# Where in a stream of expert weights the two experts with a second block stand: positions 11 and 19 instead of 4 and 5

**Trace summary.** The page is one execution under the profiler, slowest core; times in us unless marked ns, Lnnn a source line. Parts: engine busy times, 40 slices in busy tenths (PEclk is TensorE's granted clock), DMA queues, the critical chain, the costliest instruction groups (busy, mean ns, idle before and its releaser), DMA issues.

```text
span 2167.9 us, 19420 instructions
## 1 busy us (share of the span) xinstructions
PE 1983.9 (92%) x7638; PEld 1017.5 (47%) x7638; DVE 832.7 (38%) x1379; ACT 313.7 (14%) x604; POOL 153.5 (7%) x190
## 2 busy tenths in 40 slices
PE   7999999999999999999999999999949987788771
PEld 3444545544444555444444445554435554445441
DVE  0374637341387345445341002522353322222224
ACT  0011211130310232000150112321210000000000
POOL 0000022000000000001000000000001111111110
PEclk9999999999999999999999999999969999988996
DMA  6475745244125434867123221142259999999986
GB/s 245 180 271 213 236 140 179 100 141 152 57 67 211 151 134 150 335 216 278 39 78 97 68 69 59 58 164 103 113 206 415 367 419 420 421 420 418 415 366 249
DMA packets 117558, 456.44 MB, mean 211 GB/s; under 512 B 21046, under 2 KB 21404, under 8 KB 77148
## 3 DMA queue, kind: packets, MB, share of 16 engines
q1 hardware_dynamic: 87612, 312.19, 37.7%
q0 software_dynamic: 24288, 118.31, 14.8%
q10 hardware_dynamic: 5568, 24.69, 3.0%
HBM read 448.78 MB, written 26.28 MB: 219 GB/s over the span
## 4 chain that ended last, share of the span: by engine, by line
PE 78%; SPq 15%; DMA 3%; DVE 2%; issue 1%; ACT 1%; ACTq 0%; DVEq 0%; POOLq 0%
PE bank L971 40%; PE bank L974 15%; SPq L598 14%; PE bank L1002 6%; PE bank L1163 4%; PE bank L793 3%; PE bank L1174 2%; DMA RW<-in_w_up 1%; DMA RW<-ys_d 1%; PE bank L839 1%; PE bank L866 1%; PE bank L1084 1%; PE bank L826 1%; DMA RH<-in_x 1%; PE bank L808 1%
## 5 line engine op out<-in xcount | busy, mean ns | idle before, releaser
L971 PE MATMUL bank<-RW,RX 128*128 128x512 f32 (+1 forms) x1536 | 630.9, 567 | 5.5 <-ACT RA L1231 3.0
L971 PEld LDWEIGHTS bank<-RW,RX 128*128 128x128 f32 x1536 | 278.5, 190 | 328.7 <-issue 327.2
L974 PE MATMUL bank<-RX,RW 128*128 128x512 f32 x768 | 337.7, 593 | 1.6 <-ACT RA L1231 1.3
L1660 DVE SCALAR_TENSOR_TENSOR RG<-RG,ccol 128x2048 f32<-128x2048 f32 x90 | 212.4, 2360 | 126.0 <-DMA RG<-in_w_mod 120.4
L971 PE MATMUL bank<-RW,RM 128*128 128x512 f32 x576 | 249.9, 593 | 1.6 <-PE bank L971 1.3
L974 PEld LDWEIGHTS bank<-RX,RW 128*128 128x128 f32 x768 | 143.6, 191 | 168.4 <-issue 166.8
L971 PEld LDWEIGHTS bank<-RW,RM 128*128 128x128 f32 x576 | 108.4, 190 | 138.0 <-issue 137.3
L2404 DVE TENSOR_TENSOR RA<-RA,bank 128x128 f32<-128x128 f32 x34 | 9.8, 287 | 332.8 <-ACT RA L1619 332.8
L1231 ACT ACTIVATE RA<-bank 128x512 f32<-128x512 f32 (+3 forms) x167 | 83.1, 537 | 297.6 <-PE bank L793 82.5
L721 POOL DMA_DIRECT2D RG<-in_w_mod x96 | 51.4, 536 | 884.2 <-DVE RG L1660 535.2
L1163 PE MATMUL bank<-RW,RG 128*64 128x256 f32 x640 | 77.5, 398 | 21.6 <-DMA RW<-in_w_up 21.6
(11 more groups left out here) (259 smaller groups left out, 1637.9 us busy)
## 6 DMA issues: line engine op xcount, KB each, us to landing
RG<-in_w_mod POOLq DMA_DIRECT2D x96, 1024.0 KB, 5.2
RW<-in_w_in SPq DMA_DIRECT2D x72, 1024.0 KB, 5.1
RW<-in_w_out SPq DMA_DIRECT2D x24, 1024.0 KB, 5.4
RX<-in_w_gate SPq DMA_DIRECT2D x19, 1024.0 KB
RX<-in_w_up SPq DMA_DIRECT2D x19, 1024.0 KB
RW<-in_w_gate SPq DMA_DIRECT2D x19, 1024.0 KB
RW<-in_w_up SPq DMA_DIRECT2D x19, 1024.0 KB
RM<-in_w_down SPq DMA_DIRECT2D x18, 1024.0 KB
```

The costliest lines, as they stand in the source:

```text
L971: ins = nc.tensor.matmul(banks[j][:, 0:width], act[:, ka, j * P:(j + 1) * P], W[:, s, kt % 4, 0:width], start=kt == 0, stop=kt == kk - 1)
L974: ins = nc.tensor.matmul(banks[j][:, :], W[:, s, kt % 4, j * P:(j + 1) * P], act[:, kt, :], start=kt == 0, stop=kt == kk - 1)
L1660: st.do(v.scalar_tensor_tensor(out=dst, in0=x, scalar=sc, in1=y, op0=op0, op1=op1), s, n)
```

**Old kernel.**

- median of three runs: 2168.41 us
- the profiled execution: 2169.68 us
- its span: 2167.9 us
- TensorE busy over the span: 1983.9 us, 92%
- weight loads of TensorE: 1017.5 us, 47%
- VectorE, ScalarE, GpSimd busy: 38%, 14%, 7%
- HBM: 448.78 MB read, 26.28 MB written
- the queue of SP and ScalarE (q1): 312.19 MB, 37.7% of 16 engines' span
- chain that ended last, largest shares: PE 78%, SP's queue 15%, DMA 3%

**Computes.**

```
g_idx   = argmax(h @ w_group + b_group)                  # one of 4 groups
top 2   of the 8 experts of that group, by h @ w_route + b_route
act     = silu(xb @ w_gate[e]) * (xb @ w_up[e])          # 2048 -> 256
ys      = act @ w_down[e]                                # 256 -> 2048
out[t]  = sum over the token's two experts of weight * ys
```

**Patch.** The order in which the table's columns are streamed is now a list of its own, `STREAM`. The columns 3 and 4, those of the two experts with a second block, are taken out and put in again at positions 10 and 18; the other columns keep their order. Columns 5 to 11 so come at positions 3 to 9, columns 12 to 18 at 11 to 17, and from position 19 on position and column are the same number again. `BLOCKS` pairs positions with these columns, and SP loads the expert's number from the column that stands at the position.

```
+TWIN_AT = (10, 18)
...
+        STREAM = [e for e in range(NE) if not KEPT <= e < KEPT + TWINS]
+        for k in range(TWINS):
+            STREAM.insert(TWIN_AT[k], KEPT + k)
         BLOCKS = []
-        for pos in range(NE):
-            BLOCKS.append((pos, pos))
-            if KEPT <= pos < KEPT + TWINS:
-                BLOCKS.append((pos, NE + pos - KEPT))
+        for pos, col in enumerate(STREAM):
+            BLOCKS.append((pos, col))
+            if KEPT <= col < KEPT + TWINS:
+                BLOCKS.append((pos, NE + col - KEPT))
...
-                    expert_at[0] = sp.value_load(permi[0:1, n // 6:n // 6 + 1], min_val=0, max_val=NE - 1)
+                    col = STREAM[n // 6]
+                    expert_at[0] = sp.value_load(permi[0:1, col:col + 1], min_val=0, max_val=NE - 1)
```

**After the run.** The edit hardly moved the run time (-0.29%).

The changed kernel takes 2162.01 us, the median of 10 runs (2159.81 to 2164.81), against 2168.79 us for the kernel before (10 runs, 2165.68 to 2171.53). The ratio is 0.9971 with a 95% interval of 0.9962 to 0.998: 6.8 us or 0.3% less, clear of no change. The forecast was 2162.7, a gain of 5.7 us.

What follows compares the result with a forecast made beforehand. The prediction took the DMA engines' weight stream in the expert phase as the bound. Closing the hole saves 5.7 us, all other terms 0: 2168.41 - 5.7 = 2162.7 us (2164.0 from the profiled 2169.68), range 2159.0 to 2168.0.

Steps and rivals of the forecast that it cites:

- What bounds: Expert phase, about 1630 to 2100 us: DMA engines are the busy side; moving the last piece's landing moves the end.
- The hole goes: DMA idle at 1681 to 1690 us disappears, the queue never empty from 1615 us; gain taken as 5.7 us.
- Which engine counts: At the stream's end the engine landing last sets the time: its gap 5.5 us, the mean of all 6.6.
- Where the waiting begins: TensorE's first wait for a weight comes at position 5 to 8, between 1673 and 1720 us.
- The prediction's two lines: Position p's start at 12.3 us each from 1649.08, and its weights' arrival at 16.68 us each; they meet at 5.4.
- The pause at the new places: At positions 10 and 18 the next slot takes 18.5 us, covered by issued pieces, so 0 cost at each.
- The early engines may run dry: At positions 10 and 18 the early half may run dry for a moment, costing nothing since they don't land last.
- Not at the end: Neither second block's delay reaches the last positions: 13 experts follow position 18, with 57 us of slack.
- Gap worth less: Rival: the gap at 1681 to 1690 us is worth only 2.0 to 4.3 us, 2165.3 us; chance 0.14.
- The clock: Rival: TensorE's last block runs at the lower clock, gain shrinks to 4.2 us, 2164.2 us; chance 0.09.
- The hole twice: Rival: pauses at positions 10 and 18 each leave 7 us empty, 8.3 us slower, 2176.7 us; chance 0.05.
- No effect: Rival: positions 3 and 4 are not what pauses SP, so the change does nothing, 2168.4 us; chance 0.02.

Runs made afterwards that it cites:

- hole: Changed kernel with one wait more: SP issues piece 150 only when the down product of position 24 is done; 2168.86 us, ratio 1.0003 against the kernel before.
- first_stays: Against the kernel before, only one second block moved, to position 18, the first staying at position 3; 2163.25 us, ratio 0.9976.

**Why the prediction was right.**

- *What bounds.* The stage is bound by the stream of weights, and moving the last landing moved the end: the last up piece is used 6.8 us earlier and the tail behind it is 51.0 us instead of 51.2.
- *The hole goes.* Right, and mis-sized by about a microsecond. The prediction took 5.7 us, near the idle time of the engine that ends last; the phase is 6.4 us shorter. One reading in its working does not hold: that weights move from about 1690.5 us and the engines are idle until then. The first line below is the window of the kernel before that is left out in the earlier trace rows; bytes move in it already. The other two tell what moved from 1690 to 1691 and from 1691 to 1692, as queue, packets, MB and share. Until 1691 it is all q0, GpSimd's queue with the gathered rows, and the weights (q1) come only then:

```profile
1689.00:1690.00 1.00, 1.00 (x12) 0.71 (x10) 0.00 (x0) 0.00 (x0) 0.69 (x2) 1.00 0.17 70
...
q0 software_dynamic: 95, 0.39, 108.6%
...
q1 hardware_dynamic: 23, 0.19, 75.3%
```

Up to the first bytes, near 1689.8 by the share of 0.17, the engine that ended at 1685.4 was idle for 4.4 us, with the weak restart 4.8. Up to the first weights it was at least 5.6. The prediction's 5.1 is neither of the two, and that it came as near as it did is partly luck. The removed hole by itself would fit the mean over the engines, 6.6 us, as well. It is `hole`, where the first bytes are weights (0.05 MB of q1 and none of q0 from 2008 to 2009 us), that shows the rule, with a like shortfall, 6.9 us for 5.9. Where the missing microsecond lies stays open.

- *Which engine counts.* This was argued from a share of 0.45 in one window. The hole on purpose decides it, since there the two rules stand some 10 us apart, 5.9 and 15.4 us, and 6.9 was measured.
- *Where the waiting begins.* Forecast for position 5 to 8. The prediction's two lines meet at 5.4, which it moved to 6 or 7 by judgement; found at 6.
- *The pause at the new places.* The interval was right and its description was not. From position 10's start at 1751.40 to the first new issue at 1769.04 it is 17.6 us, which is the 18.5 of the prediction less its 0.8 until bytes move. But the prediction also said that every free slot has long been issued by then, and looked for pauses of some 18 us in SP's rows. SP was still issuing at 1755.68, so its pause is 13.4 us. An issue takes SP about 3 us here (3.14 for the one at 1755.68) and 0.33 where the pause has ended (1769.04), so it still had pieces to issue when position 10 began. That did no harm: the share is 1.02 over 1764 to 1784 us.
- *The early engines may run dry.* They did, for a moment, at position 18: 0.94 over 1900 to 1908 us. At position 10 they did not.
- *Not at the end.* A second block is swallowed by the waits behind it when 13 experts follow it. With two it costs 3.6 us and with none 10.7. So there is a cost, and position 18 is far from it.
- *The rivals.* Gap worth less: no, it was worth more. The clock: first halves at the lower level came earlier (5.36 us at 1735.75), but the last block ran at 3.67 us a half, so nothing was lost; a last block at the lower level did not occur in these traces and its price was not measured. The hole twice: no, and even with the two side by side at positions 10 and 11 the share fell no lower than to 0.84 in one microsecond. No effect: no, `first_stays` has the hole gone and nearly the whole gain by moving one number.

**What to carry to other kernels.**

In a stream through a ring of buffers, extra work on one buffer is free where the consumer waits for the stream and enough is issued ahead, and costs where the consumer is behind and hands out places at its own pace; so find both regimes in windows of the DMA share, and keep such work out of the first and out of the last few steps. Price a hole in the transfers by the engine that finishes last, not by the mean share, and expect to be a microsecond low. And look at how raggedly a long stream ends: if the share thins out over many microseconds, some engines carry more, and evening that out can be worth more than closing the hole.

**What the hardware showed that was not expected.**

Small row-wise transfers beside a big stream had a large part in setting its engines some 20 us apart over 490 us, 4%. With rows of a block in the lowest partitions the share fell from 0.56 to 0.13 over 2096 to 2116 us; with the rows dealt out in turn it fell from 0.89 to 0.12 over 2096 to 2108. A hole late in the stream also brings the engines together, and that gained nothing: what counts is when the last engine ends. The edit is one permutation table, and it gained more (8.7 us) than the change under study (6.8 us).
